# Sixteen of 32 gathers of expert rows moved in between the gates' indirect adds, with their dot steps in earlier slots

**Profile.** How to read it: one execution, slowest core, us unless ns; L and a number is a source line. 1 busy time by engine, 2 the same in 40 slices (tenths; PEclk the granted TensorE clock), 3 DMA queues, 4 the chain that set the end, 5 groups by cost and what they waited for, 6 DMA issues and landing times.

```text
span 2778.9 us, 39718 instructions
## 1 busy us (share of the span) xinstructions
PE 2757.4 (99%) x15369; PEld 2437.3 (88%) x15369; DVE 1989.0 (72%) x2637; ACT 1274.3 (46%) x1543; POOL 677.6 (24%) x484
## 2 busy tenths in 40 slices
PE   9999999999999999999999999999999999999998
PEld 8888888998988889888899999999988888888887
DVE  6657867665666656775689999766587777777765
ACT  4435644554334444554455555544434443344334
POOL 0000016222000000000068787887710110100001
PEclk9999999999999999999999999999999999999999
DMA  6556644556655554445467777866689888888765
GB/s 244 191 202 235 220 167 158 203 208 232 216 183 195 182 199 173 159 151 182 171 203 232 227 229 234 248 211 205 221 322 357 336 339 328 338 317 329 297 221 178
DMA packets 158715, 642.09 MB, mean 231 GB/s; under 512 B 47280, under 2 KB 80176, under 8 KB 87600
## 3 DMA queue, kind: packets, MB, share of 16 engines
q1 hardware_dynamic: 71568, 513.95, 51.0%
q0 software_dynamic: 47616, 84.03, 9.3%
q10 hardware_dynamic: 39424, 42.75, 5.2%
HBM read 612.48 MB, written 26.33 MB: 230 GB/s over the span
## 4 chain that ended last, share of the span: by engine, by line
PE 74%; POOL 17%; issue 4%; DMA 2%; DVE 2%; ACT 1%; SPq 0%; POOLq 0%; ACTq 0%; DVEq 0%
PE bank L1180 25%; PE bank L601 18%; POOL gates_dram L1958 17%; PE bank L697 12%; PE bank L606 10%; DMA gates_dram<-R 2%; PE bank L586 2%; PE bank L930 2%; PE bank L886 1%; DVE wlo L2009 1%; PE bank L795 1%; PE bank L953 1%; PE bank L871 0%; PE bank L774 0%; PE bank L857 0%
## 5 line engine op out<-in xcount | busy, mean ns | idle before, releaser
L2009 DVE TENSOR_TENSOR wlo<-raw,whi 128x2048 fp32r<-128x2048 f32 (+1 forms) x482 | 1099.9, 2282 | 616.4 <-ACT whi L1236 612.8
L1236 ACT ACTIVATE whi<-raw 128x2048 fp32r<-128x2048 f32 (+1 forms) x483 | 920.0, 1905 | 1208.6 <-PE bank L601 581.0
L601 PE MATMUL bank<-hT,whi 128*128 128x448 f32 (+1 forms) x3776 | 876.2, 380 | 0.0
L601 PEld LDWEIGHTS bank<-hT,whi 128*128 128x128 f32 x3776 | 690.7, 189 | 84.8 <-issue 0.2
L1958 POOL DMA_INDIRECT gates_dram<-R x224 | 491.2, 2193 | 784.9 <-ACT R L1766 676.8
L606 PEld LDWEIGHTS bank<-hT,wlo 128*128 128x128 f32 x3776 | 471.0, 192 | 17.6 <-DVE wlo L2009 4.9
L606 PE MATMUL bank<-hT,wlo 128*128 128x224 f32 (+1 forms) x3776 | 474.0, 278 | 4.5 <-DVE wlo L2009 4.5
L1180 PE MATMUL bank<-whi,ghi 128*128 128x512 f32 x1008 | 269.7, 389 | 1.3 <-DVE glo L2882 1.2
L1180 PE MATMUL bank<-wlo,ghi 128*128 128x512 f32 x1008 | 269.5, 389 | 0.0
L1180 PE MATMUL bank<-whi,glo 128*128 128x512 f32 x1008 | 269.5, 389 | 0.0
L697 PE MATMUL bank<-whi,hT 128*128 128x512 f32 x1016 | 243.9, 392 | 0.5 <-DVE hT L1998 0.3
(11 more groups left out here) (398 smaller groups left out, 2366.2 us busy)
## 6 DMA issues: line engine op xcount, KB each, us to landing
raw<-stream SPq DMA_DIRECT2D x483, 1024.0 KB, 5.1
gates_dram<-token_scale POOLq DMA_DIRECT2D x128, 128.0 KB, 4.9
R<-gates_dram ACTq DMA_DIRECT2D x128, 112.0 KB, 4.6
R<-cmpw ACTq DMA_DIRECT2D x16, 512.0 KB, 5.4
acts_dram<-R ACTq DMA_DIRECT2D x32, 224.0 KB, 5.7
R<-acts_dram ACTq DMA_DIRECT2D x64, 112.0 KB, 5.4
gates_dram<-R POOLq DMA_INDIRECT x224
xres<-x SPq DMA_DIRECT2D x2, 1024.0 KB, 6.2
```

Source lines behind the costliest of these rows:

```text
L601: return mm(bank[to][:, 0:2 * (T - lo)], whi[t][:, k * P:(k + 1) * P], both_parts, start=(at == 0), stop=(at == KC - 1))
L1236: A(whi[t][:, 0:w], raw[r][:, 0:w], ACT.Copy).then_inc(hi_ready[t], 1)
L2009: V.tensor_tensor(wlo[r][:, 0:w], raw[r][:, 0:w], whi[t][:, 0:w].bitcast(F32), ALU.subtract).then_inc(lo_ready[t], 1)
```

**Old kernel.**

| what | before |
| --- | --- |
| median of 3 runs | 2780.03 us (2779.7 to 2780.79) |
| the profiled execution | 2780.73 us, span 2778.9 us |
| TensorE (PE) busy | 2757.4 us, 99% |
| VectorE (DVE) busy | 1989.0 us, 72% |
| ScalarE (ACT) busy | 1274.3 us, 46% |
| GpSimd (POOL) busy | 677.6 us, 24% |
| indirect adds, L1958 | 224, mean 2193 ns |
| gathers from v, L1967 | 32, mean 996 ns |
| waits of TensorE for another engine, 1430 us to the end | L606 on VectorE's wlo 4.5 us; L1180 on VectorE's glo 1.2 us |

**Computes.**

```python
def peer_ffn(x, w_q, keys, u, v):
    q = (xt @ w_q).reshape(T, PEER_HEADS, 2, PEER_KEY_DIM // 2)
    scores = jnp.einsum('thpd,pnd->thpn', q, keys)
    s_top, i_top = lax.top_k(scores, PEER_TOPK)
    ...
    s_fin, pos = lax.top_k(cand, PEER_TOPK)
    idx = jnp.take_along_axis(cand_idx, pos, axis=-1)
    gate = jax.nn.softmax(s_fin, axis=-1)
    ...
        ub = jnp.take(u, ib, axis=0)
        act = jax.nn.gelu(jnp.einsum('thkd,td->thk', ub, xb), approximate=False) * gb
        vb = jnp.take(v, ib, axis=0)
        return jnp.einsum('thk,thkd->td', act, vb)
```

**Patch.** Sixteen of the 32 gathers of u rows are issued inside the loop of the adds: gather n (0 to 15) follows the add whose number is 145 + 5n, and four adds follow the last of them. The first one waits for the indices, and each for its row buffer. The dot steps of these sixteen are done in slots 86 to 128 of the 256 (one every 14/5 slots), the other sixteen from slot 131 on (one every 9/4 slots), and the steps on v from slot 169 on, also one every 9/4. Before, the 64 steps began in slot 116, one every 9/5.

```diff
--- before.py
+++ after.py
@@ -78,9 +78,14 @@
 LANE_K = TOPK // LANES
 STEPS = PH * LANE_K
 MOVED_K = TOPK - SPARSE * TOPK // P
-LANES_AT, INDEX_AT, WEIGH_AT, DOTS_AT = 70, 76, 78, 116
-STEP_AT = {DOTS_AT + 9 * n // 5 + (2 if n >= STEPS else 0): n for n in range(2 * STEPS)}
-VALUES_AT = DOTS_AT + 9 * STEPS // 5 + 2
+LANES_AT, INDEX_AT, WEIGH_AT, DOTS_AT = 70, 76, 78, 86
+EARLY = 16
+GATHER_AFTER = {PH * (TOPK + MOVED_K) - 4 - 5 * (EARLY - 1 - n): n for n in range(EARLY)}
+OTHERS_AT = DOTS_AT + 14 * (EARLY - 1) // 5 + 3
+VALUES_AT = OTHERS_AT + 9 * (STEPS - EARLY) // 4 + 2
+STEP_AT = {**{DOTS_AT + 14 * n // 5: n for n in range(EARLY)}, **{OTHERS_AT + 9 * n // 4: EARLY + n for n in range(STEPS - EARLY)},
+           **{VALUES_AT + 9 * n // 4: STEPS + n for n in range(STEPS)}}
+assert sorted(STEP_AT.values()) == list(range(2 * STEPS))
 FOLD_AT = max(STEP_AT) + 1
 FOLDED_AT = {FOLD_AT + 4 + 2 * j: j for j in range(LANES)}
 
@@ -1951,6 +1956,15 @@
             for q in range(2):
                 pool.wait_ge(zeroed[q], 16 * (NK // 2))
 
+            def gather_rows(n):
+
+                pool.wait_ge(row_free, ROW_FREE + max(1, n))
+                rows_of_expert = u_rows if n < STEPS else v_rows
+                nc.gpsimd.indirect_dma_start(
+                    expert_row[n % 2], None, rows_of_expert,
+                    bass.IndirectOffsetOnAxis(ap=index_lane[:, n % STEPS:n % STEPS + 1], axis=0)).then_inc(row_in[n % 2], 16)
+
+            scatters = 0
             for h in range(PH):
                 pool.wait_ge(head_moved, HEAD_MOVED + h + 1)
                 for k in range(TOPK):
@@ -1958,15 +1972,15 @@
                         nc.gpsimd.indirect_dma_start(
                             gates_dram, bass.IndirectOffsetOnAxis(ap=cell_u[:, b, h, k:k + 1], axis=0),
                             gate_of[:, b, h, k:k + 1], None, compute_op=ALU.add).then_inc(scattered, 16)
+                        scatters += 1
+                        if scatters in GATHER_AFTER:
+                            if GATHER_AFTER[scatters] == 0:
+                                pool.wait_ge(index_ready, INDEX_READY + 1)
+                            gather_rows(GATHER_AFTER[scatters])
                 pool.wait_ge(scattered, 16 * (TOPK + MOVED_K) * (h + 1))
 
-            pool.wait_ge(index_ready, INDEX_READY + 1)
-            for n in range(2 * STEPS):
-                pool.wait_ge(row_free, ROW_FREE + max(1, n))
-                rows_of_expert = u_rows if n < STEPS else v_rows
-                nc.gpsimd.indirect_dma_start(
-                    expert_row[n % 2], None, rows_of_expert,
-                    bass.IndirectOffsetOnAxis(ap=index_lane[:, n % STEPS:n % STEPS + 1], axis=0)).then_inc(row_in[n % 2], 16)
+            for n in range(EARLY, 2 * STEPS):
+                gather_rows(n)
 
             pool.wait_ge(fnw_in, 16)
             for b, c in ((0, 0), (0, 1), (0, 3), (1, 0), (1, 1)):
```

**Outcome.** The edit cost 0.91% of the run time.

| what | before | after |
| --- | --- | --- |
| median | 2779.86 us (4 runs, 2778.98 to 2780.79) | 2805.33 us (4 runs, 2803.69 to 2805.86) |
| ratio after / before | | 1.0091, 95% interval 1.0073 to 1.0108 |
| profiled execution | 2780.73 us, span 2778.9 us | 2805.26 us, span 2802.5 us |
| first matmul of the v phase starts | 2072.14 us | 2095.60 us |
| last add starts, and has landed | 2000.48, 2007.8 us | 2065.86, 2068.9 us |

The change makes the kernel slower by 0.91%. All of it arises ahead of the v phase: the first matmul there starts 23.5 us later, and the span is 23.6 us longer. In the trace after, the lines have moved: the adds are L1972, the gathers L1963, the dots L2906, the weighing L2925, ScalarE's rounding L1241, VectorE's subtraction L2023, the gate tiles' loads L1814, and TensorE's two lines of the u phase L606 and L611.

A forecast was written before the change was run, and what follows sets the result against it. TensorE, busy 99% of the span, was taken to bound the kernel. Its standstill of about 25 us, less the 7.8 us won, gave net +17 us, 2797 us; another 20 us made 2817 us, range 2795 to 2840.

The forecast's parts named there:

- The gain: 7.8 us for the old standstill in slot 116: At the first dot step, VectorE's 8.16 us wait for its row cost TensorE 7.8 us, which the change removes.
- all early rows would lie ready for their dots: With dots starting at slot 86, rows are already there, so the wait seen in slot 116 goes.
- The first gather waits 24 us for its buffer: In GpSimd's queue, the gather after the sixth head's fifth add, at 1794, loses 24 us until weighing ends at 1817.7.
- The third gather waits 12 us for the first dot: In GpSimd's queue, it arrives near 1845.5 and waits until 1858 for the dot of slot 86: 12 us.
- sixteen gathers cost 21 us: The gathers placed among GpSimd's adds take about 1.3 us each, 21 us in all.
- the sum forecast: GpSimd's two waits and its gathers, 24, 12 and 21 us, put the last add's landing near 2065.
- The spacing of 2.53 us an add: GpSimd's pace, taken from three heads of 28 adds that ran from 1781.3 to 2007.8 us.
- ScalarE stands 29 us, TensorE about 25: At the first gate tile's load, the late last add stops ScalarE 29 us and thereby TensorE about 25.
- Another 20 us for adds held by VectorE, late rows and a lower clock: On top of the net +17 us: adds held during VectorE's two-tile work, late rows and slower clock after standstills, 20 us.
- the 28 us of slack: GpSimd's adds could land 28 us later, from 2007.8 to 2035.7, before ScalarE needs them for the first gate tile.

**Why the prediction was right in direction, and where it was too high.**

The main cause of the slowdown: the sixteen gathers stand in GpSimd's one queue between the adds and wait there for things that VectorE does in fixed slots, and the adds behind them inherit the waits. The last add landed at 2068.9 us and not at 2007.8; ScalarE needs it for the first gate tile in slot 122 and stood 29.0 us, and TensorE stood 22.4 us for ScalarE. With the last head's 28 adds left out, and all sixteen early gathers and dots kept, the kernel took 2772.7 us where the change takes 2805.3 and the kernel before 2779.9 (2783.9 in the runs beside it).

- **The gain: 7.8 us for the old standstill in slot 116.** About right. With only two gathers between the adds and the dots in their old slots the kernel took 2773.1 us; the profiled spans differ by 8.2 us, and the kernel before ran from 2778.9 to 2787.4 us beside it. That all early rows would lie ready for their dots did not hold: in the changed kernel two of the sixteen dots waited, 3.41 and 6.54 us.
- **The first gather waits 24 us for its buffer, since the weighing in slot 78 still reads it.** Right: 25.05 us. With the weighing five slots earlier, and the dots with it, this wait went, the third gather's fell to 1.07 us, and the kernel took 2787.4 us, 18.0 us less than the change. With the first head's 28 adds left out it still took 2805.5 us: GpSimd only waited longer, 46.9 us, and issued that gather at the same time. So it is the place of the wait that counts and not the amount of work ahead of it.
- **The third gather waits 12 us for the first dot, and sixteen gathers cost 21 us.** The first is 2.7 us too high, the second 6.5 too low, and the two misses cancel in part. The wait was 9.3 us, and the gathers took 23.3 us plus 0.3 us ahead of each of the fourteen that waited for nothing, 27.5 us. With the first wait that is 61.9 us; the sum forecast was 57, with a landing near 2065, and the last landing moved by 61.1 us (2068.9 - 2007.8). The spacing of 2.53 us an add that led to these places leaves out the stops at the ends of the heads; from 1781.3 to 2007.8 us 84 adds come to 2.70 us each.
- **ScalarE stands 29 us, TensorE about 25.** Right for ScalarE, 29.0 us; TensorE stood 22.4 us for it, 2.6 less than forecast.
- **Another 20 us for adds held by VectorE, late rows and a lower clock.** This is the step that was mis-sized, and it makes up most of the 12 us by which the forecast of 2817 us was too high. Late rows cost TensorE one standstill of 3.5 us. The lower clock cost about 3.1 us after it (two groups of matmuls that took 3.76 and 4.67 us where 1.94 and about 3.4 are usual) and 2.8 us after the long one (fifteen matmuls in 5.97 us, about 3.2 at the usual pace). That makes 9.4 us where 20 stood. With the 22.4 us and without the 7.8 us of the old standstill it gives 24.0 us; the spans differ by 23.6. The adds held by VectorE have no part of their own in it: they act through the last landing alone.

What the held adds did to that landing can be counted. The 84 adds of the last three heads took 189.2 us, 4.0 us more than before the change, and GpSimd stood 1.0 us longer for landings at the ends of heads. Against this the last add landed 1.5 us after its end where it had been 4.3, the first of these heads began 0.3 us earlier, and a gap of 3.0 us between two adds of the kernel before, which the trace puts down to nothing, has no counterpart, which saves 2.7. So the holds were not free; other things happened to cancel them, and 61.9 us of waits and gathers came out as 61.1 us of delay.

Why the adds cost no more than that can be read from two stretches of GpSimd's groups (line, engine, operation, tile, count, busy us, mean ns, idle before), the first with dots among the adds, the second while VectorE stood with the rest:

```profile
L1972 POOL DMA_INDIRECT gates_dram<-R x44 | 106.1, 2412 | 23.1 <-issue 12.8 <-DMA gates_dram<-R 10.3
```

```profile
L1972 POOL DMA_INDIRECT gates_dram<-R x11 | 17.4, 1578 | 3.4 <-issue 3.4
```

From 1860 to 2000 us an add took 2412 ns, where before the change the same stretch had 2189: over 44 adds that is 9.8 us lost. From 2046 us on, an add took 1578 ns, 0.6 us under the old mean: over 11 adds that is 6.8 us back. The slow chain stops the engine that slows it.

The hold itself is seen add by add in the change's timeline:

```profile
1938.89 2.29 DVE L2023 TENSOR_TENSOR wlo<-raw,whi 128x2048 fp32r<-128x2048 f32 x1
1939.40 3.22 POOL L1972 DMA_INDIRECT gates_dram<-R  x1 [0.31 <-issue]
...
1947.82 1.54 POOL L1972 DMA_INDIRECT gates_dram<-R  x1 [0.30 <-issue]
```

The add that starts under VectorE's subtraction (1938.89 to 1941.18) ends 1.44 us after it; the one at 1947.82, which starts with VectorE at rest, takes 1.54 us in all. Of the 84 adds of these three heads 46 start under a VectorE instruction on two tiles of 128x2048, the subtraction, the dot or the weighing, and each of them ends 1.41 to 1.45 us after it; the other 38 take 1.54 to 1.60 us. Eight of the sixteen gathers start so, and each ends 0.88 us after it. The Trainium skill, in "SBUF — State Buffer", section "Who interferes with whom", states that a VectorE instruction with two SBUF inputs contends with a GpSimd instruction that reads SBUF. The trace agrees, with 3.22 us against 1.54 us, as an indirect add takes its offsets and its gates from tiles in SBUF.

**What to carry to other kernels.**

Before work is put into another engine's in-order queue, list what each inserted instruction waits for and when that comes: here a buffer freed in slot 78 and a dot in slot 86 cost the adds behind them 34 us, more than the 28 us of slack that the chain had (from the last landing at 2007.8 us to the gate tile's load at 2043.58, less the 7.8 us that were to be won). The standstill was removed with two gathers alone, issued after adds 215 and 220, which need no dot and come after the weighing (2773.1 us); with sixteen, even the kernel that left out a head's adds was no faster beyond 0.4 us (2772.7). And a delay that a busy engine causes must not be summed over the whole chain: once the chain is late enough to stop that engine, the chain runs faster, as the last eleven adds did here.

**What was not expected.**

The adds' pace depends on what VectorE does as they start: 2412 ns on average with dots, 2189 without them, 1578 while VectorE stands. But a hold falls on whichever instruction starts under VectorE's work: with the weighing and the dots five slots earlier, adds took 2228 ns from 1860 to 2000 us and gathers 1978, where the change has 2412 and 1195. And one head's landing, on which GpSimd stood 3.22 us in the change, took 10.42 us when the loads of the tokens' rows had been issued just ahead of it; the cause of that was left open.
